# A hybrid decoder block: column order of the result sums, one wide product per attention head, idle first matmuls, and a first weight chunk in two parts

**Trace summary.** The page is one execution under the profiler, slowest core; times in us unless marked ns, Lnnn a source line. Parts: engine busy times, 40 slices in busy tenths (PEclk is TensorE's granted clock), DMA queues, the critical chain, the costliest instruction groups (busy, mean ns, idle before and its releaser), DMA issues.

```text
span 1255.4 us, 13660 instructions
## 1 busy us (share of the span) xinstructions
PE 1175.1 (94%) x5566; PEld 587.2 (47%) x5566; DVE 291.4 (23%) x603; ACT 179.0 (14%) x351; POOL 43.1 (3%) x36
## 2 busy tenths in 40 slices
PE   7999999999999999999999989898999998999987
PEld 5678888886543334333333324243333333333322
DVE  3302647261421120211211020202021111111012
ACT  3033333201200101001010000010010100010102
POOL 1000003800000000000000000000000000000000
PEclk9999999999999999999999999999999999999999
DMA  7645722766799999999999999999999999999995
GB/s 199 215 132 184 276 97 105 268 248 254 288 395 430 426 428 427 429 425 428 428 426 428 428 427 428 429 428 426 428 427 427 429 427 427 428 428 427 427 426 214
DMA packets 56255, 452.34 MB, mean 360 GB/s; under 512 B 8037, under 2 KB 9183, under 8 KB 31103
## 3 DMA queue, kind: packets, MB, share of 16 engines
q1 hardware_dynamic: 56190, 451.42, 87.3%
HBM read 450.35 MB, written 1.06 MB: 360 GB/s over the span
## 4 chain that ended last, share of the span: by engine, by line
PE 58%; DMA 38%; DVE 3%; ACT 1%; issue 0%; SPq 0%; DVEq 0%; ACTq 0%
PE bank L1430 23%; PE bank L1219 15%; DMA arena<-in_w_down_e 14%; DMA w_gate_sb<-in_w_down_e 10%; DMA w_up_sb<-in_w_down_e 7%; DMA w_down_sb<-in_w_down_e 7%; PE banks L1383 3%; PE banks L1430 3%; PE bank L1332 2%; PE bank L1223 2%; PE banks L1610 2%; PE bank L1610 2%; DVE arena L919 1%; DMA w_down_sb<-in_w_in 1%; PE bank L1527 1%; PE banks L1253 0%
## 5 line engine op out<-in xcount | busy, mean ns | idle before, releaser
L1430 PE MATMUL bank<-arena 128*64 128x512 f32 x1024 | 231.7, 599 | 20.6 <-DMA arena<-in_w_gate_e 5.9
L1219 PE MATMUL bank<-arena,w_down_sb 128*128 128x256 f32 x1024 | 225.4, 381 | 2.4 <-DMA w_down_sb<-in_w_in 1.2
L1219 PEld LDWEIGHTS bank<-arena,w_down_sb 128*128 128x128 f32 x1024 | 194.6, 191 | 30.6 <-DMA w_down_sb<-in_w_in 1.6
L1430 PEld LDWEIGHTS bank<-arena 128*64 128x64 f32 x1024 | 71.7, 137 | 162.5 <-issue 136.4
L1430 PE MATMUL bank<-w_gate_sb,arena 128*64 128x512 f32 x512 | 115.0, 596 | 10.5 <-DMA w_gate_sb<-in_w_gate_e 4.5
L1430 PE MATMUL bank<-w_up_sb,arena 128*64 128x512 f32 x512 | 115.1, 596 | 8.4 <-DMA w_up_sb<-in_w_up_e 3.2
L1430 PE MATMUL bank<-w_down_sb,arena 128*64 128x512 f32 x480 | 109.5, 603 | 9.3 <-DMA w_down_sb<-in_w_up_e 4.1
L1095 DVE TENSOR_SCALAR arena<-bank 128x512 f32<-128x512 f32 x32 | 22.1, 691 | 249.9 <-PE bank L1430 248.7
L1006 DVE TENSOR_TENSOR arena<-banks,g2T 128x512 f32<-128x512 f32 (+1 forms) x32 | 21.9, 683 | 226.1 <-PE banks L1383 225.2
L1430 PEld LDWEIGHTS bank<-w_up_sb,arena 128*64 128x64 f32 x512 | 35.9, 137 | 79.0 <-issue 66.8
L1430 PEld LDWEIGHTS bank<-w_gate_sb,arena 128*64 128x64 f32 x512 | 35.0, 137 | 80.8 <-issue 62.0
(11 more groups left out here) (292 smaller groups left out, 865.4 us busy)
## 6 DMA issues: line engine op xcount, KB each, us to landing
arena<-in_w_gate_e SPq DMA_DIRECT2D x26, 2048.0 KB, 43.5
arena<-in_w_up_e SPq DMA_DIRECT2D x26, 2048.0 KB, 43.1
arena<-in_w_down_e SPq DMA_DIRECT2D x24, 2048.0 KB, 42.2
w_down_sb<-in_w_in SPq DMA_DIRECT2D x14, 2048.0 KB, 8.3
w_gate_sb<-in_w_gate_e SPq DMA_DIRECT2D x14, 2048.0 KB, 43.5
w_up_sb<-in_w_up_e SPq DMA_DIRECT2D x14, 2048.0 KB, 44.3
w_down_sb<-in_w_down_e SPq DMA_DIRECT2D x12, 2048.0 KB, 41.5
w_gate_sb<-in_w_down_e SPq DMA_DIRECT2D x12, 2048.0 KB, 40.9
```

The costliest lines, as they stand in the source:

```text
L1219: ins = eng.matmul(ps[:, n * T:(n + 1) * T], w[:, k, (2 * b + n) * P:(2 * b + n + 1) * P], rhs[:, k, :], start=(k == 0), stop=(k == KC - 1))
L1430: ins = eng.matmul(ps[b * JB:(b + 1) * JB, :], lhsT, w[:, h * CH:(h + 1) * CH], **flags)
```

**Starting point.**

| | before |
|---|---|
| time, median of 3 runs | 1256.4 us (1255.06 to 1257.24) |
| the profiled execution | 1257.14 us, its span 1255.4 us |
| PE busy | 1175.1 us, 94% of the span |
| ACT / DVE / POOL busy | 179.0 / 291.4 / 43.1 us |
| DMA | 452.34 MB, mean 360 GB/s; 426 to 430 GB/s in nearly every slice from the 13th to the 39th |
| chain that ended last | PE 58%, DMA 38%, DVE 3%, ACT 1% |

**Reference program.**

```python
h = rms_norm(x, norm_mix_g)
proj = h @ w_in                                  # 1024 x 7168: xr, gr, q, k, v, two gates
y_rnn = scan(conv(xr), block-diagonal gates) * gelu(gr)
# per head: w = softmax(q1 k1^T + bias) - lam * softmax(q2 k2^T + bias);  o = w @ v
y_att = rms_norm(o, subln_g) * (1 - lam_init)
merged = g0 * (y_rnn @ w_proj_rnn) + g1 * (y_att @ w_proj_att)
x = x + merged @ w_out
hf = rms_norm(x, norm_ffn_g)
# router: top 4 of 32 experts per token, softmax weights
# expert e: g = min(hf @ w_gate_e, 7); u = clip(hf @ w_up_e, -7, 7)      (with biases)
#           y = ((u + 1) * g * sigmoid(1.702 g)) @ w_down_e              (with bias)
x = x + sum over the token's experts of weight * y
out = rms_norm(x, norm_final_g)
```

**Change tried.** The four sums are no longer opened by a matmul of `x2p` with the identity. TensorE writes each bank once with a small bf16 product (`mark_written`), and ScalarE then overwrites the bank with a copy of `x2p` that puts the columns in natural order, ahead of its copies of the turned job table. The copies of the job outputs, the final scalings and the final gain then need no reordering, and the reordered copy of the gain goes. In each head the two products with the first value tile become one of 256 columns. TensorE begins with ten matmuls of the identity whose result nobody reads. ScalarE does one square root of a constant before the input is there. The first chunk is loaded in two transfers of 1 MB, and its two units are worked off by halves of the contraction: rows 0 to 511 of all four column blocks, then rows 512 to 1023. The small products on the vectors and the relative bias follow both units instead of the first, and two small exponentials on ScalarE follow the copy of the second unit.

The declarations of semaphores and of the dropped tile are left out.

```diff
@@ -40,6 +40,7 @@
 MORE = JOBS - NE
 BODY = 5
 RING = 5
+WARM = 10
 CH = 512
 NQ = 2
 
...
@@ -294,8 +294,12 @@
                 if i >= 2:
 
                     eng.wait_ge(s["unit_done"], units_through(i - 2))
-                eng.dma_start(wst[:, i % 2], w[:, col:col + CH].rearrange("(k p) n -> p k n", p=P)
-                              ).then_inc(chunk_loaded[i % 2], 16)
+                src = w[:, col:col + CH].rearrange("(k p) n -> p k n", p=P)
+                if i == 0:
+                    eng.dma_start(wst[:, 0, 0:KC // 2, :], src[:, 0:KC // 2, :]).then_inc(s["first_half_loaded"], 16)
+                    eng.dma_start(wst[:, 0, KC // 2:KC, :], src[:, KC // 2:KC, :]).then_inc(chunk_loaded[0], 16)
+                else:
+                    eng.dma_start(wst[:, i % 2], src).then_inc(chunk_loaded[i % 2], 16)
 
             chunk(0)
             for r, a in ((V_CONVB, A["conv_b"]), (V_LAM, A["lru_lambda"])):
@@ -515,6 +519,8 @@
         @block.scalar
         def _(eng):
 
+            eng.wait_ge(s["identity_ready"], 2)
+            eng.activation(st[:, 0, 3:4], ident[:, 0:1], ACT.Sqrt)
             for t in range(TT):
                 eng.wait_ge(s[f"x_loaded_{t}"], 16)
                 eng.activation(tile(2 + t)[:, 0:4, :].rearrange("p a b -> p (a b)"), hn[:, t, :], ACT.Square,
@@ -529,10 +535,6 @@
                     eng.activation(hT[:, c, t * P:(t + 1) * P], bank[2 + 2 * t][:, c * P:(c + 1) * P],
                                    ACT.Copy, scale=gainT[:, c:c + 1]
                                    ).then_inc(s["norm_low_ready"], 1)
-            eng.wait_ge(s["softplus_in"], 1)
-            eng.activation(sp[:, 1, :], sp[:, 0, :], ACT.Exp, scale=-1.0).then_inc(s["softplus_exp"], 1)
-            eng.wait_ge(s["lambda_sums_ready"], 2)
-            eng.activation(lam[:, 2:4], lam[:, 0:2], ACT.Exp).then_inc(s["lambda_exps_ready"], 1)
 
             def unit_out(u):
 
@@ -558,6 +560,11 @@
 
             for u in range(unit("xr"), unit("v", 3) + 1):
                 unit_out(u)
+                if u == unit("xr", 1):
+                    eng.wait_ge(s["softplus_in"], 1)
+                    eng.activation(sp[:, 1, :], sp[:, 0, :], ACT.Exp, scale=-1.0).then_inc(s["softplus_exp"], 1)
+                    eng.wait_ge(s["lambda_sums_ready"], 2)
+                    eng.activation(lam[:, 2:4], lam[:, 0:2], ACT.Exp).then_inc(s["lambda_exps_ready"], 1)
 
             eng.wait_ge(s["vectors_ready"], 1)
             for n in range(KC):
@@ -666,6 +673,12 @@
                 exps_of_logits(t)
 
             eng.activation(st[:, 0, 1:2], ones[:, 0:1], ACT.Sigmoid)
+            for t in range(TT):
+                for h in range(2):
+
+                    eng.wait_ge(s["sums_marked"], 2 * t + h + 1)
+                    eng.activation(columns_of(bank[4 + 2 * t + h][:, :]), by_step(x2p[:, t, h * CH:(h + 1) * CH]), ACT.Copy
+                                   ).then_inc(s["sums_seeded"], 1)
             eng.wait_ge(s["table_turned"], 1)
             eng.activation(slotT, bank[3][0:NE, 0:T], ACT.Copy)
             eng.activation(gateT, bank[3][0:NE, T:2 * T], ACT.Copy).then_inc(s["table_out"], 1)
@@ -688,9 +701,9 @@
 
                     ps = bank[1 if b else 3]
                     eng.wait_ge(job["down_done"], it * (2 * BODY) + (2 * i + b + 1))
-                    eng.activation(by_step(ys[1 - b][JB:P]), columns_of(ps[JB:P, :]), ACT.Copy
+                    eng.activation(ys[1 - b][JB:P], ps[JB:P, :], ACT.Copy
                                    ).then_inc(job["output_half_out"], 1)
-                    eng.activation(by_step(ys[b][0:JB]), columns_of(ps[0:JB, :]), ACT.Copy
+                    eng.activation(ys[b][0:JB], ps[0:JB, :], ACT.Copy
                                    ).then_inc(job["output_out"], 1)
 
                 sigmoid(0)
@@ -707,7 +720,7 @@
 
                     eng.activation(st[:, 0, 2:3], ones[:, 0:1], ACT.Sqrt)
                     eng.wait_ge(job["down_done"], it * (2 * BODY) + (2 * i + 2))
-                    eng.activation(by_step(ys[0][JB:P]), columns_of(bank[1][JB:P, :]), ACT.Copy
+                    eng.activation(ys[0][JB:P], bank[1][JB:P, :], ACT.Copy
                                    ).then_inc(job["output_out"], 1)
 
             with eng.Fori(0, turns) as it:
@@ -722,7 +735,7 @@
             def final_scale(t):
 
                 eng.wait_ge(s["result_inverse"], t + 1)
-                eng.activation(columns_of(result[:, t, CH:D]), by_step(bank[5 + 2 * t][:, :]), ACT.Copy,
+                eng.activation(result[:, t, CH:D], bank[5 + 2 * t][:, :], ACT.Copy,
                                scale=small[:, t, 4:5]).then_inc(s["result_scaled"], 1)
 
             final_square(0, 0, 0)
@@ -1145,9 +1158,7 @@
             one_pair(turns, 0, False)
 
             eng.wait_ge(job["down_done"], turns * (2 * BODY) + 2)
-            eng.tensor_copy(by_step(ys[1][0:JB]), columns_of(bank[0][0:JB, :])).then_inc(job["last_high_out"], 1)
-            eng.wait_ge(s["final_norm_loaded"], 16)
-            eng.tensor_copy(by_step(gfp), columns_of(gfrow[:, 0:CH])).then_inc(s["gain_permuted"], 1)
+            eng.tensor_copy(ys[1][0:JB], bank[0][0:JB, :]).then_inc(job["last_high_out"], 1)
 
             eng.wait_ge(job["scattered"], turns * (4 * BODY) + 6)
             link(eng.tensor_copy(uc, bank[5][:, :]))
@@ -1160,14 +1171,14 @@
 
             def low(t):
                 eng.wait_ge(s["result_inverse"], t + 1)
-                eng.scalar_tensor_tensor(out=columns_of(result[:, t, 0:CH]), in0=by_step(bank[4 + 2 * t][:, :]),
-                                         scalar=small[:, t, 4:5], in1=by_step(gfp), op0=ALU.mult, op1=ALU.mult
+                eng.scalar_tensor_tensor(out=result[:, t, 0:CH], in0=bank[4 + 2 * t][:, :],
+                                         scalar=small[:, t, 4:5], in1=gfrow[:, 0:CH], op0=ALU.mult, op1=ALU.mult
                                          ).then_inc(s["fin_low"], 1)
 
             eng.wait_ge(s["result_squared_high"], 1)
             mean_square(0, "result", 1)
             inverse(0)
-            eng.wait_ge(s["gain_permuted"], 1)
+            eng.wait_ge(s["final_norm_loaded"], 16)
             low(0)
             mean_square(1, "result", 3)
             inverse(1)
@@ -1180,6 +1191,8 @@
         @block.tensor
         def _(eng):
             eng.wait_ge(s["identity_ready"], 2)
+            for _ in range(WARM):
+                eng.matmul(bank[6][:, 0:P], ident[:, :], ident[:, :], start=True, stop=True)
             eng.wait_ge(s["gain_loaded"], 16)
             eng.transpose(bank[7][:, 0:KC], gain[:, :], ident[0:KC, 0:KC]).then_inc(s["gain_turned"], 1)
             def turn(src, t, ready, turned):
@@ -1224,21 +1237,30 @@
                                          start=(k == 0), stop=(k == KC - 1))
                 ins.then_inc(s["unit_done"], 1)
 
-            for n in range(4):
-
-                product(unit("xr") + n, rhs=hT, ready=None if n else lambda k: (
-                    (s["norm_low_ready"], KC // 2 + k + 1) if k < KC // 2 else (s["norm_high_ready"], k + 1)))
-                if n == 0:
-
-                    eng.wait_ge(s["gain_ready"], 1)
-                    eng.wait_ge(s["vectors_loaded"], 16 * 7)
-                    eng.transpose(bank[7][:, 0:NV], pv[:, :], ident[0:NV, 0:NV]).then_inc(s["vectors_turned"], 1)
-
-                    eng.wait_ge(s["constants_ready"], 1)
-                    eng.wait_ge(s["rel_loaded"], 16)
-                    eng.wait_ge(s["onehot_loaded"], 16)
-                    eng.matmul(bank[6][0:H, 0:DIFFS], rel[:, :], onehot, start=True, stop=True
-                               ).then_inc(s["bias_vector_done"], 1)
+            for first in (0, KC // 2):
+                eng.wait_ge(chunk_loaded[0] if first else s["first_half_loaded"], 16)
+                for u in range(2):
+                    for n in range(2):
+                        for k in range(first, first + KC // 2):
+                            if u == n == 0:
+                                eng.wait_ge(s["norm_high_ready"] if first else s["norm_low_ready"],
+                                            k + 1 if first else KC // 2 + k + 1)
+                            f = 2 * u + n
+                            ins = eng.matmul(bank[u][:, n * T:(n + 1) * T], wst[:, 0, k, f * P:(f + 1) * P], hT[:, k, :],
+                                             start=(n == 0 and k == 0), stop=(k == KC - 1), skip_group_check=True)
+                    if first:
+                        ins.then_inc(s["unit_done"], 1)
+            eng.wait_ge(s["gain_ready"], 1)
+            eng.wait_ge(s["vectors_loaded"], 16 * 7)
+            eng.transpose(bank[7][:, 0:NV], pv[:, :], ident[0:NV, 0:NV]).then_inc(s["vectors_turned"], 1)
+
+            eng.wait_ge(s["constants_ready"], 1)
+            eng.wait_ge(s["rel_loaded"], 16)
+            eng.wait_ge(s["onehot_loaded"], 16)
+            eng.matmul(bank[6][0:H, 0:DIFFS], rel[:, :], onehot, start=True, stop=True
```

(34 more changed lines are left out.)

**Forecast.** TensorE sets the pace up to about 340 us, then expert weights at 426 to 430 GB/s, plus a tail of about 20 us. Gains 3.1 + 1.5 + 0.2 + 1.0 + 0.9 = 6.7 give 1249.7 us, range 1246.0 to 1253.9.

**Outcome.** Change in run time: -0.42%.

The changed kernel takes 1250.12 us (median of 6 runs, 1249.68 to 1251.85) against 1255.73 us before (6 runs beside it, 1253.80 to 1257.24): 5.6 us less, ratio 0.9958 with a 95% interval of 0.9949 to 0.9968. The profiled execution took 1250.36 us, its span is 1248.5 us.

A forecast was written before the change was run, and what follows sets the result against it.

The forecast's parts named there:

- Time saved early counts in full, inside the later pairs nothing: Whole kernel: mixing-stage savings count in full because the weight stream starts when TensorE frees ring places; later-pair savings count nothing.
- The first product at 9.8 us, minus 3.1: Opening: with half the chunk enough and the 1.28 us table load gone, first product starts near 9.8 us, not 12.91.
- The ten idle products give back 1.5 us: Opening: 1.66 us went to slow matmuls after an idle start, transposes ran at twice warm spacing; idle products return 1.5.
- the opening, forecast at 4.6 us: Opening: the earlier first product, minus 3.1 us, together with the ten idle products, 1.5 us.
- The four identity products, 1.0: Router's end: four products of about 1 us leave TensorE; of 2.4 us of missing transfer, 1.0 is counted as gain.
- Four strided copies of 1.15 us on ScalarE: Router's end: copies of some 1.15 us each precede the job table, ending about when TensorE asks for it.
- The plain scalings at the end, 0.9: Tail: last scaling falls from 1.19 to about 0.6 us, the one before shortens the second mean's wait: minus 0.9.
- One wide product per head, 0 to 0.3: Heads: the same 384 columns pass, so the gain is 0 to 0.3 us.

**Why the prediction was right, and where its steps were off.**

The time forecast was 1249.7 us, the time measured is 1250.12 us. The forecast gain was 6.7 us, counted from a median of 1256.4 us; measured are 5.6 us, from 1255.73 us. The mechanism held where it was tested, and two sizes were wrong in opposite ways, so the close total is partly luck.

**The main cause.** The kernel ended 5.6 us earlier because TensorE reached the first pair of jobs earlier, by two parts. With the opening of before put back alone, the kernel took 1252.25 us, 2.1 more than changed (2.5 by the ratios to the kernel before, measured beside each). With the four sums opened by identity products put back alone, it took 1253.03 us, 2.9 more (1.8 by the ratios; 3.2 in the traces). The last 0.7 us is the plain scaling at the end, by traces only: behind the landing of the last weights 20.74 us passed before and 20.0 to 20.1 in each of the seven other traces. From the second job of the first pair to that landing, 875.87 us passed before and 875.60 after; six of the seven traces of the changed kernel and its variants have between 875.34 and 875.83 us. In these, whatever TensorE saved ahead of that point reached the end, one for one. The seventh, whose identity products read with a stride, has 873.85 us: there 4.9 of 6.7 added us arrived, and why stays open.

**"Time saved early counts in full, inside the later pairs nothing": right where it was tested.** Four identity products more in front of the last pair, 3.70 us of work, gave 1250.26 us, no change; four such products ahead of the first pair gave 1253.03 us in runs made beside these. In front of the last pair TensorE had already freed every place that a load still had to fill. In the pairs between, no run added work; that time saved there counts nothing rests on the stream of weights, which shows no gap there.

**The first product at 9.8 us, minus 3.1: too large.** It started at 11.08 us, minus 1.8. The forecast took away the table load of 1.28 us and left every other duration as it stood. But the earlier multiply on VectorE now ran beside GpSimd's fill of 128x3072 and took 1.94 us instead of 0.75. With the fill held back it took 0.75 again, and the product started at 9.65 us. Part of the miss is the clock: in another trace of the changed opening, with the clock full throughout, the product started at 10.52 us. The Trainium skill's "SBUF — State Buffer", section "SBUF: two separate sides", says that GpSimd and a VectorE operation in a 2-port perf mode share a port pair as an exclusive lock and that the later one fully blocks. The traces are near that: in six of them the multiply started at 5.80 to 7.03 us, while the fill ran until about 7.37 us, and in all six it ended at 7.91 to 7.93 us, whatever its start. That this multiply runs in such a mode is not shown by a trace.

**The ten idle products give back 1.5 us: too large.** In the changed kernel's trace the clock was full for the first eight transposes, but the granted clock was 0.50 from 10 to 12 us (the lower level, 1.2 GHz), and the first 64 records took 14.83 us instead of 14.0. Without the idle products one trace had them in 14.87 us, and the first product of `v` started 0.4 to 1.7 us later than in the four traces with them, 1.0 on average. Over eight traces the first products lost 0.2 us on average with idle products, 0.9 without. The 1.66 us in the trace of before was the most unlucky of them: the old opening, put back in the changed kernel, lost 0.17. "TensorE: Matmul & The Clock Gate" of the Trainium skill, section "What's actually happening", calls the number of slow matmuls at the start variable from run to run of one kernel; these traces agree.

So the opening, forecast at 4.6 us, measured at 2.1 us by medians, 2.5 by the ratios (2.6 between the two traces of before and after, which hold that unlucky start).

**The four identity products, 1.0: too small.** They were 3.2 us in the chain (4.02 against 0.81 for the small products that mark the banks), and 2.9 by the medians. The forecast took the gain from the transfer that the stream was missing in two stretches, 2.4 us, and counted 1.0 of it. The missing transfer was no measure of the gain: each half of a ring place is freed by TensorE, so the stream moved with it as a whole, and from the first product of `v` to the landing of the last weights the kernel before took 3.6 us more. Why the shortfall is smaller than that isn't shown. With the products back, the three stretches from 349 to 367 us ran at 377, 373 and 354 GB/s instead of 419 to 433.

**Four strided copies of 1.15 us on ScalarE: wrong in size, harmless.** They took 0.55 us each, and the job table's own copies behind them were done 1.8 us before TensorE needed them. The forecast size is that of a scaling that writes SBUF with a stride (1.15 and 1.19 us); these copies write PSUM.

**The plain scalings at the end, 0.9: nearly right,** 0.72 us. **One wide product per head, 0 to 0.3: right,** 0.12 us over eight heads; the wide product took 0.43 us in the chain where the two took 0.44.

By the medians the opening was forecast 2.5 us too large and the sums 1.9 us too small. That the two nearly cancelled is luck, and it is why the total fits better than its terms.

**What to carry to other kernels.**

Find the point from which the bottleneck stream runs full; here work on the engine that feeds it counted one for one before that point and nothing in front of the last pair, and a control run with the same work placed late shows it cheaply. Such a control speaks only for its own place: put one in the middle of the stream too. When a change starts an operation earlier, look at what the other engines do in its new time slot, not only at what it waited for. And a loss read once in the first microseconds of a trace is one draw: price it with two or three traces.

**What the runs showed of the hardware that was not expected.**

- VectorE's multiply of 128x1024 (float32) took 1.94 to 2.11 us in five traces in which it started about 1.5 us before the end of a GpSimd fill, and 0.75 us with the fill held back.
- A float32 identity product of 512 columns took 1.05 us in the chain with a contiguous moving operand and 1.83 to 1.92 us when that operand was read with a step of 512 bytes (1.99 against 1.12 us in the timeline for one product). The Trainium skill's "SBUF — State Buffer", section "Door 1: The DMA port swizzle", says that accesses which cross to a new 16-byte line pay a penalty; the trace agrees for TensorE.
- ScalarE's copy of 128x512 took 0.55 us when it wrote PSUM with a step of four elements, while its scaling took 1.15 and 1.19 us when it wrote SBUF with that step (0.68 and 0.69 us without). Its copies of 64x512 that read PSUM with that step took 0.59 us, the same as without it.
- The granted clock can read 1.00 where matmuls run at half pace: with the idle products left out, the 16 transposes took 3.68 us in rows that show 1.00, 0.23 us each, where others took 1.09 us for eight. In the changed kernel the drop to 0.50 (1.2 GHz) is in the rows (busy us of each engine, granted clock, DMA share, GB/s):

```profile
9.00:10.00 1.00, 0.74 (x4) 0.68 (x4) 1.00 (x5) 0.87 (x4) 0.00 (x0) 0.67 1.04 406
10.00:11.00 1.00, 1.00 (x7) 0.93 (x6) 0.31 (x2) 0.53 (x3) 0.00 (x0) 0.50 1.06 390
11.00:12.00 1.00, 1.00 (x5) 0.82 (x4) 0.67 (x3) 0.61 (x3) 0.00 (x0) 0.50 1.11 316
12.00:13.00 1.00, 1.00 (x4) 0.84 (x3) 0.46 (x2) 0.00 (x0) 0.00 (x0) 0.62 1.13 313
```
